# One hybrid decoder layer: the expert stage computed from both whole expert tables instead of gathered rows

## The chip, the cores and the metric

The kernel runs on 1 core of one Trainium2 chip. The metric is the device time of one execution in microseconds (us). An execution computes one layer for 256 prompt tokens and 8 sample tokens; everything is fp32.

## The reference, cut to what matters

A layer is an input projection, two attention mixers, a merge, a layer norm (`h`), an expert stage called PEER, and a last layer norm. The change is in PEER and in how the position biases are made. Cut:

```
q = (h @ wq)                              # 8 heads x 2 halves x 128
s = q . keys                              # per head and half: 128 scores
sv, si = top_k(s, 16)                     # both halves
cand   = sv[0][:, None] + sv[1][None, :]  # 16 x 16 sums
fs, fpos = top_k(cand, 16)                # 16 experts per token and head
eidx   = si[0] * 128 + si[1]              # one of 128 * 128 = 16384 experts
g      = softmax(fs)
act    = gelu(h . u_tab[eidx])            # one dot product of 1024 per expert
out    = sum over heads, picks of (g * act) * v_tab[eidx]
y      = LN2(alpha * h + out)
```

`u_tab` and `v_tab` are 16384 x 1024 fp32, 64 MiB each. Each token uses 8 x 16 = 128 of the 16384 experts. The two mixers add to their scores a bias that depends only on the distance between query and key (a table of 32 buckets).

## The kernel before, in words

Prompt tokens stand in two tiles of 128 partitions (`tt` 0 and 1); the 8 sample tokens are the third (`tt` 2). Each engine has an instruction stream of its own, written out by hand in the order in which it runs; engines meet at semaphores. There is no planner.

**Ahead of PEER.** SP loads tables, `xT` and weight tiles of 512 KB into an 8-slot `ring`; TensorE multiplies the tiles with 264 token columns (L822, then L1015, L1093, L1115). The biases are made on the chip: L810 multiplies a one-hot matrix with the table, the result goes through DRAM (`bias_scr`) and back in shifted form (L493); L966 and L970 do the same for the sample tokens' bias, and L1350 copies it out of PSUM.

**Queries and search.** For each of 16 (head, half) pairs TensorE computes a query tile (L1149, 8 matmuls of 128x128 weights on 264 columns) and its key scores (L1140, 3 matmuls). ScalarE copies both out of PSUM (L721, L725, L727). VectorE's `find` (L1555 to L1600) then finds a head's 16 experts: it has four parts and runs once per tile and head, 17 times in all (8 + 8 for the prompt, 1 for all sample rows). `normalise` (L1607, L1608) makes the softmax weights.

**Expert rows.** A *turn* is 8 gathers. Each gather (L557, GpSimd queue) fetches for each of 128 tokens one row of 8 KB, `u` and `v` of one expert side by side (`peer_uv`), into one of 8 slots of `uv_rows`. VectorE multiplies the `u` half with the token's `h` and adds up (L1619); ScalarE takes gelu of two sums (L740), multiplies with the softmax weight (L746) and writes a diagonal matrix with it (L750); TensorE multiplies the diagonal with the `v` half, two matmuls of 512 columns per slot (L1170 in `add_rows`), into PSUM banks that hold `alpha * h` (`residual`, L1156). Then the slot is free (`v_used`), and GpSimd may issue its next gather. There are 16 gathers per head and tile, 256 for the prompt, and 8 for the sample tokens (L1172).

**The order around it.** TensorE computes six queries first, then one query after every second group of gathered rows until the 16 are done; VectorE runs `find` for a later head between its dot products. `layer_norm` (L1532 to L1542) of tile 0 runs during tile 1; that of tile 1 and of the sample tokens at the end, and SP writes `y` out.

```
for c in range(2):
    row = uv_rows[:, slot, D + c * 512:D + (c + 1) * 512]
    last = mm(ps[:, 4 + 2 * tt + c, :], diag[:, q, s, :], row, start=False, stop=stop)
last.then_inc(v_used, 1)
```

Of the kernel before, what the change touches and what calls it, by code (L numbers as in the profile page):

```python
# [18 lines left out]
F32 = mybir.dt.float32  # L19
U32 = mybir.dt.uint32  # L20
# [64 lines left out]
C_DIAG = C_IDX + 16  # L85
# [69 lines left out]
def hybrid_layer(nc, a):  # L155
    ctx = ExitStack()
    with ctx:
# [3 lines left out]
        def sem(name):  # L161
# [60 lines left out]
        x_flat = x_n[:, :, :].rearrange("p t d -> p (t d)")  # L222
        brev = x_flat[0:16, 0:384]
# [26 lines left out]
        h_rep = feat_r[:, 8192:9216]  # L250

        kv_flat = kv_n[:, :, :, :].rearrange("p t n c -> p (t n c)")
        diag = kv_flat[:, 0:2048].rearrange("p (g s k) -> p g s k", g=GROUPS, s=UNROLL)
# [12 lines left out]
        best = kv_flat[:, 3520:3552].rearrange("p (c k) -> p c k", c=2)  # L266
        bexp = kv_flat[:, 3552:3584].rearrange("p (c k) -> p c k", c=2)
        gsum = sb("gsum", [P, 2])
        nbest = sb("nbest", [P, 2])
        alpha_id = qa_r[:, 0:P]  # L270
        ln_rows = pg_r[:, 0:4096].rearrange("p (n d) -> p n d", n=4)
        gk = sb("gk", [P, 3, P])
        eidx = sb("eidx", [P, 3, P], U32)
        idx_r = sb("idx_r", [P, 2, SLOTS], U32)
        dots = sb("dots", [P, GROUPS, UNROLL])
        gel = sb("gel", [P, GROUPS, UNROLL])
        wts = sb("wts", [P, GROUPS, UNROLL])
# [5 lines left out]
        bias_scr = nc.dram_tensor("bias_scr", (16, SHIFTS, 384), F32).ap()  # L283
# [6 lines left out]
        cst_in, tab_in, oh_in, pt_in, xT_in, x_in = (sem(n) for n in ("cst_in", "tab_in", "oh_in", "pt_in", "xT_in", "x_in"))  # L290
# [3 lines left out]
        brev_mm, brev_sb, bscr_out, bias_in = (  # L294
            sem(n) for n in ("brev_mm", "brev_sb", "bscr_out", "bias_in"))
# [14 lines left out]
        biasd_mm, biasd_sb, qbd_sb, ez_sb, sd_mm = (  # L310
            sem(n) for n in ("biasd_mm", "biasd_sb", "qbd_sb", "ez_sb", "sd_mm"))
# [8 lines left out]
        idx_st, idx_go = sem("idx_st"), sem("idx_go")  # L320
# [13 lines left out]
        oh_rev = feat_r[0:33, 0:384]  # L334
        oh_d = pg_r[0:32, 4096:4096 + PAST]
# [31 lines left out]
        def _(sp):  # L367
            sp.dma_start(tabx[:, :], a["tab_ext"]).then_inc(tab_in, 16)
            sp.dma_start(tabd[:, :], a["tab_dec"]).then_inc(tab_in, 16)
            sp.dma_start(oh_rev, a["onehot"][:, 0:384]).then_inc(oh_in, 16)  # L370
            sp.dma_start(xT_r[:, :], a["xT"]).then_inc(xT_in, 16)
            sp.dma_start(oh_d, a["onehot"][0:32, 384:384 + PAST]).then_inc(oh_in, 16)
            sp.dma_start(cst[:, :], a["consts"]).then_inc(cst_in, 16)
# [7 lines left out]
            for n in range(RING):  # L381
                weight(n)

# [50 lines left out]
            for i, nm in enumerate(("ln1_g", "ln1_b", "ln2_g", "ln2_b")):  # L434
# [14 lines left out]
            sp.wait_ge(h_sb, 3)  # L449
            sp.dma_start(h_scr, x_n[0:NB, 2, :]).then_inc(hs_out, 16)  # L450
            sp.wait_ge(hs_out, 16)
            sp.dma_start(h_rep, h_scr.unsqueeze(1).broadcast_to([NB, TOPK, D])).then_inc(hrep_in, 16)
            sp.wait_ge(sc_sb, 32)
            sp.dma_start(s_scr, scores[0:NB, 4096:6144]).then_inc(ss_out, 16)
            sp.wait_ge(ss_out, 16)
            sp.dma_start(scores[0:ROWS_S, 4096:4352], s_scr.rearrange("b (h k) -> (b h) k", h=NH)).then_inc(ss_in, 16)
            sp.wait_ge(nm_sb, FOUND_S)
            sp.dma_start(g_scr.rearrange("b (h k) -> (b h) k", h=NH), gk[0:ROWS_S, 2, 0:TOPK]).then_inc(gs_out, 16)
            sp.dma_start(e_scr.rearrange("b (h k) -> (b h) k", h=NH), eidx[0:ROWS_S, 2, 0:TOPK]).then_inc(es_out, 16)
            sp.wait_ge(gs_out, 16)  # L460
            sp.wait_ge(es_out, 16)
            with nc.allow_non_contiguous_dma(reason="a small re-layout"):
                for h in range(NH):
                    sp.dma_start(gk_s[:, h:h + 1], g_scr.rearrange("n (h k) -> n k h", h=NH)[:, :, h:h + 1]).then_inc(gks_in, 16)
                    sp.dma_start(eidx_s[:, h:h + 1], e_scr.rearrange("n (h k) -> n k h", h=NH)[:, :, h:h + 1]).then_inc(eis_in, 16)
            sp.wait_ge(y_sb, 1)
            sp.dma_start(a["y_prompt"][0:P, :], x_n[:, 0, :]).then_inc(out_y, 16)
            sp.wait_ge(y_sb, 2)
            sp.dma_start(a["y_prompt"][P:TP, :], x_n[:, 1, :]).then_inc(out_y, 16)
            sp.wait_ge(y_sb, 3)  # L470
            sp.dma_start(a["y_sample"], x_n[0:NB, 2, :]).then_inc(out_y, 16)
            sp.wait_ge(out_y, 48)
# [5 lines left out]
        def _(pool):  # L478
# [3 lines left out]
            pool.wait_ge(brev_sb, 1)  # L482
            pool.dma_start(bias_scr, brev[:, :].unsqueeze(1).broadcast_to([16, SHIFTS, 384])).then_inc(bscr_out, 16)
# [3 lines left out]
            with pool.Fori(0, NPG) as g:  # L487
                load_segment(pool, g, ct_in)
            pool.wait_ge(bscr_out, 16)

            for s in range(P // SHIFTS):
                rows = slice(s * SHIFTS, (s + 1) * SHIFTS)
                pool.dma_start(bias_p[rows, :, :], bass.AP(tensor=bias_scr.tensor, offset=127 - s * SHIFTS,  # L493
                                                           ap=[[383, SHIFTS], [SHIFTS * 384, 16], [1, TP]])).then_inc(bias_in, 16)
            with pool.Fori(NPG, NB * NPG - 2 * (T_MRG // 2)) as g:
                load_segment(pool, g, ct_in)
            pool.wait_ge(w_used, W_MRG)
            pool.memset(qz[:, :, :, :], 0.0).then_inc(qz_zero, 1)
            pool.dma_start(win_k, a["win_kT"].rearrange("b p k -> p b k")).then_inc(winpg_in, 16)
# [41 lines left out]
            def fetch_turn(turn, half, idx_ap):  # L541

                zero = isinstance(turn, int) and turn == 0
                pool.tensor_copy(idx_r[:, half, :], idx_ap).then_inc(idx_st, 1)  # L544
                pool.wait_ge(idx_st, turn + 1)

                pool.sem_inc(idx_go, 1)
                for g in range(TURN_G):
                    if not zero:

                        pool.wait_ge(v_used, turn * SLOTS + (UNROLL * (g + 1) - SLOTS))

                        pool.sem_inc(idx_go, 1)
                    for s in range(UNROLL):
                        slot = g * UNROLL + s
                        off = bass.IndirectOffsetOnAxis(ap=idx_r[:, half, slot:slot + 1], axis=0)
                        pool.indirect_dma_start(uv_rows[:, slot, :], None, a["peer_uv"], off).then_inc(uv_in[slot], 16)  # L557

            def rows_of_head(tt, h):

                pool.wait_ge(e_sb, found(tt, h))

                pool.sem_inc(idx_go, 1)
                for i in range(HEAD_T):
                    fetch_turn(h * HEAD_T + (TURN0[tt] + i), i, eidx[:, tt, bass.ds(h * TOPK + i * SLOTS, SLOTS)])

            for tt in range(2):
                rows_of_head(tt, 0)
                with pool.Fori(1, NH) as h:
                    rows_of_head(tt, h)  # L570
            pool.wait_ge(eis_in, 16 * NH)
            fetch_turn(TURN0[2], 0, eidx_s[:, :])
# [3 lines left out]
        def _(act):  # L576
            act.wait_ge(brev_mm, 1)
            nc.scalar.copy(brev[:, :], ps[0:16, 0, 0:384]).then_inc(brev_sb, 1)


# [18 lines left out]
            act.wait_ge(bscr_out, 16)  # L599
# [96 lines left out]
            def deviation(n):  # L696

                tt = n
                r = P if tt < 2 else NB
# [7 lines left out]
            act.wait_ge(ln_in, 80)  # L707
# [21 lines left out]
            def expert_exps(count, c):  # L729

                r = (P, ROWS_S)[c]
                act.wait_ge(fsub_sb, count)
                nc.scalar.activation(bexp[0:r, c, :], best[0:r, c, :], ACT.Exp, bias=nbest[0:r, c:c + 1],
                                     accum_out=gsum[0:r, c:c + 1]).then_inc(gexp_sb, 1)
# [1076 lines left out]
```

## Time and profile before

| | |
|---|---|
| median of 2 runs | 1208.35 us (1208.27 to 1208.43) |
| the profiled execution's own time | 1208.08 us |
| its span, first to last instruction | 1206.4 us |
| TensorE, weight loads (beside TensorE) | 1003.4 us busy (83%), 559.7 us |
| VectorE, ScalarE, GpSimd | 631.3 us (52%), 333.1 us (28%), 354.0 us (29%) |
| HBM read | 383.68 MB |
| granted TensorE clock, mean | 0.935 of full speed |

Busy shares are averages over stages with different limits; a stage's own limit is seen in the windows over it, in the chain of work that ended last, and in what each engine waits for. The granted clock is given per stretch; 1.00 is 2.4 GHz and 0.50 is 1.2 GHz, and a stretch in between mixes the two.

### The profile page before, as it was taken

To read this page: it belongs to the slowest core of one execution; us is meant where nothing else is said; L and a number is where in the kernel's file an instruction comes from. 1 tells how busy PE (TensorE), PEld (TensorE's weight loads), DVE (VectorE), ACT (ScalarE), POOL (GpSimd) and SP (SyncE) were. 2 spreads that over 40 slices of the span, in tenths; PEclk is the share of its full clock that TensorE was granted. 3 is DMA by queue.
4 is the path that set the end of the run, shared out by engine and by line. 5 is a ranking of instruction groups with operands and counts; after the bars stand their busy time and mean duration, and the time that the engine had idled before them with its cause. 6 is when DMAs were issued, how large, how long until landed. Compare 5 with 4: busy or idle time off the path is not lost.

```text
span 1206.4 us, 14035 instructions
## 1 busy us (share of the span) xinstructions
PE 1003.4 (83%) x3610; PEld 559.7 (46%) x3610; DVE 631.3 (52%) x1586; ACT 333.1 (28%) x1035; POOL 354.0 (29%) x424
## 2 busy tenths in 40 slices
PE   6998899988999997699998687778758776877774
PEld 5885465647566886355553233223323322333220
DVE  0001246533101326655756776788686678677546
ACT  1112123403000012242343234324333443334222
POOL 3320210010110000233434444444424444444540
PEclk9999879989788997799999999999989999899998
DMA  9981378773685772889999999999989999999994
GB/s 328 222 307 64 136 240 245 237 260 122 226 298 183 289 279 88 312 354 365 370 374 401 422 420 422 422 422 398 404 335 401 422 415 422 387 413 422 422 420 189
DMA packets 77655, 387.76 MB, mean 321 GB/s; under 512 B 11615, under 2 KB 14840, under 8 KB 43360
## 3 DMA queue, kind: packets, MB, share of 16 engines
q0 software_dynamic: 44464, 299.56, 62.4%
q1 hardware_dynamic: 29064, 82.85, 20.4%
q10 hardware_dynamic: 4080, 4.78, 1.3%
q8 instruction: 23, 0.38, 0.1%
q14 instruction: 24, 0.20, 0.0%
HBM read 383.68 MB, written 7.66 MB: 324 GB/s over the span
## 4 chain that ended last, share of the span: by engine, by line
PE 51%; DMA 21%; DVE 13%; issue 9%; ACT 4%; POOL 1%; SPq 0%; DVEq 0%; POOLq 0%; ACTq 0%
DMA big<-peer_uv,idx_r 20%; PE ps L1170 15%; PE ps L822 7%; PE ps L1015 5%; DVE big L1619 4%; PE ps L1149 3%; PE ps L1115 2%; PE ps L1093 2%; PE ps L863 2%; PE ps L1063 1%; PE ps L953 1%; PE ps L955 1%; POOL big L557 1%; PE ps L900 1%; ACT kv_n L750 1%
## 5 line engine op out<-in xcount | busy, mean ns | idle before, releaser
L1170 PE MATMUL ps<-big,kv_n 128*128 128x512 f32 x1024 | 490.4, 629 | 144.4 <-ACT kv_n L750 140.0
L557 POOL DMA_INDIRECT big<-peer_uv,idx_r x264 | 283.7, 1075 | 398.9 <-PE ps L1170 341.5
L1170 PEld LDWEIGHTS ps<-big,kv_n 128*128 128x128 f32 x1024 | 196.2, 199 | 431.9 <-issue 219.1
L1619 DVE CUSTOM_DVE_ANT_0 big<-big,x_n 128x1024 f32<-128x1024 f32 x256 | 308.2, 1224 | 166.2 <-DMA big<-peer_uv,idx_r 153.7
L740 ACT ACTIVATE gel<-dots 128x2 f32<-128x2 f32 x132 | 26.8, 203 | 415.1 <-DVE dots L1619 415.1
L750 ACT ACTIVATE kv_n<-cst,wts 128x128 f32<-128x128 f32 (+1 forms) x264 | 90.8, 391 | 4.3
L822 PE MATMUL ps<-xT_r,ring 128*128 128x264 f32 x368 | 84.4, 394 | 1.0 <-DMA ring<-wall 1.0
L822 PEld LDWEIGHTS ps<-xT_r,ring 128*128 128x128 f32 x368 | 71.4, 194 | 14.9 <-ACTq L581 2.3
L1015 PE MATMUL ps<-feat_r,ring 128*128 128x264 f32 x256 | 70.6, 441 | 0.0
L746 ACT ACTIVATE wts<-gk,gel 128x1 f32 (+1 forms) x256 | 61.6, 287 | 13.8 <-PE ps L1170 0.4
L1149 PE MATMUL ps<-xT_r,ring 128*128 128x264 f32 x256 | 62.1, 399 | 2.4 <-ACT xT_r L712 2.4
L1015 PEld LDWEIGHTS ps<-feat_r,ring 128*128 128x128 f32 x256 | 55.7, 221 | 12.1 <-issue 0.9
L1149 PEld LDWEIGHTS ps<-xT_r,ring 128*128 128x128 f32 x256 | 50.0, 197 | 16.1 <-issue 5.4
L1223 DVE COPY kv_n<-ps 128x512 f32<-128x512 f32 x4 | 2.8, 692 | 100.4 <-PE ps L840 100.4
L544 POOL COPY idx_r<-eidx 128x8 uint32 (+1 forms) x32 | 8.1, 254 | 123.5 <-DVEq L1601 123.3
L1455 DVE TENSOR_TENSOR big<-ps,cst 128x128 f32<-128x128 f32 x8 | 2.3, 293 | 72.2 <-PE ps L1076 72.2
L362 POOL DMA_DIRECT2D ring<-pack_kv x16 | 8.7, 545 | 103.3 <-issue 102.7
L344 POOL DMA_DIRECT2D big<-pack_cmp x42 | 22.7, 540 | 41.5 <-issue 41.4
L740 ACT ACT_TABLE_LOAD x23 | 29.5, 1283 | 11.2 <-DVE dots L1619 10.8
L642 ACT ACTIVATE big<-big,small 128x128 f32<-128x128 f32 (+2 forms) x64 | 25.9, 407 | 19.8 <-DVE small L1295 14.4
L863 PE MATMUL ps<-big,ring 128*128 128x512 f32 x64 | 31.0, 612 | 0.0
L1115 PE MATMUL ps<-big,ring 128*128 128x264 f32 x128 | 29.7, 387 | 1.4 <-DVE big L1474 1.4
(297 smaller groups left out, 996.3 us busy)
## 6 DMA issues: line engine op xcount, KB each, us to landing
ring<-wall SPq DMA_DIRECT2D x73, 512.0 KB, 7.6
ring<-pack_kv SPq DMA_DIRECT2D x80, 320.0 KB, 3.5
big<-pack_cmp POOLq DMA_DIRECT2D x42, 128.0 KB, 11.9
ring<-pack_kv POOLq DMA_DIRECT2D x16, 320.0 KB, 5.7
pg_r<-pack_kv SPq DMA_DIRECT2D x16, 320.0 KB, 5.7
pg_r<-pack_kv POOLq DMA_DIRECT2D x16, 320.0 KB, 6.0
big<-peer_uv,idx_r POOLq DMA_INDIRECT x264
win_sample<-win_state SPq DMA_DIRECT2D x1, 4088.0 KB
```

The lines of the kernel that those rows point to most:

```text
L557: pool.indirect_dma_start(uv_rows[:, slot, :], None, a["peer_uv"], off).then_inc(uv_in[slot], 16)
L642: nc.scalar.activation(v, v, ACT.Exp, bias=small[:, 8 * (s % 2) + i:8 * (s % 2) + i + 1], accum_out=small[:, 8 * (s % 2) + 4 + i:8 * (s % ...
L740: nc.scalar.activation(gel[:, q, :], dots[:, q, :], ACT.Gelu).then_inc(gel_sb, 1)
L746: own.loose(nc.scalar.activation(wts[:, q, s:s + 1], weight_of(s), ACT.Copy, scale=gel[:, q, s:s + 1]))
L750: nc.scalar.activation(out, src, ACT.Copy, scale=wts[:, q, s:s + 1]).then_inc(diag_sb, 1)
L822: last = mm(ps[:, j % 2, 0:T], ring[:, j, k * P:(k + 1) * P], xT[:, k, :], start=(k == 0), stop=(k == KD - 1))
L863: mm(ps[:, 4 + 2 * c + g, :].rearrange("p (a n) -> p a n", n=8), w, ct[:, :, c, g, i, :], start=(i == 0), stop=(i == 7))
L1015: last = mm(ps[:, MRG_BANK[i], 0:T], ring[:, W_SLOT[n], k * P:(k + 1) * P], xT2[:, k, :], start=(k == 0), stop=(k == KD - 1))
L1115: last = mm(ps[:, n % 2, 0:T], ring[:, W_SLOT[w], k * P:(k + 1) * P], mT[:, k, :], start=(k == 0), stop=(k == KD - 1))
L1149: last = mm(ps[:, n % 2, 0:T], ring[:, W_SLOT[w], k * P:(k + 1) * P], xT[:, k, :], start=(k == 0), stop=(k == KD - 1))
L1170: last = mm(ps[:, 4 + 2 * tt + c, :], diag[:, q, s, :], row, start=False, stop=stop)
L1619: v.tensor_tensor_reduce(out=uv_rows[:, slot, 0:D], in0=uv_rows[:, slot, 0:D], in1=hrow, scale=1.0, scalar=0.0, op0=ALU.mult, op1=ALU.add, ...
```

## The change

- **The first table, all experts.** The transposed `u` table (`peer_uT`, new input) is streamed by SP in 64 loads of 1 MB (*pairs*: two groups of 128 experts) through four slots that lie over `ring`. For each pair TensorE multiplies both groups with all 256 prompt tokens: 2 x 8 matmuls of 128x128 weights on 256 columns. ScalarE writes gelu of the result into `act_T` (128 experts x 128 groups x 256 tokens), which lies over the arena of most earlier buffers.
- **The square of weights.** Per prompt token GpSimd writes `first_of` (128 picks x 128: where is the pick's first index), VectorE `second_of` (the same for the second index, times the softmax weight), and TensorE multiplies the two: a 128 x 128 matrix with the weights of all 16384 experts of this token. VectorE multiplies a set of 8 tokens of it onto `act_T`. 32 sets.
- **The second table.** `v` is streamed in 64 loads of 1 MB (`peer_v2`); TensorE multiplies `act_T` with it, 8 matmuls of 512 columns per pair.
- **Order.** All 16 queries run before the first pair. `find` no longer stands between dot products; its results are kept in `picked` and `gk` and transposed into `pickT`. Softmax is done once per tile. The sample tokens still gather, 8 times, during the second table.
- **Biases** are handed in ready-made (`bias_p`, `bias_d`) and loaded by GpSimd's queue; L810, L493, L966, L970, L1350 go. `layer_norm` makes two passes over a tile in place of three.

The core of the diff:

```diff
@@ constants
+PAIRS = NH * 8
+DEPTH = 4
+U_ORDER = [*range(0, 42), *range(54, 64), *range(42, 46), *range(50, 54), *range(46, 50)]
+V_ORDER = [62, 63, *range(0, 62)]
+U_STEPS = [("pair", n) for n in range(PAIRS)]
+U_STEPS[59:59] = [("picks", 0), ("picks", 1)]
+EXPS_AT = 55
+SCORES_HELD = {42: 8, 50: 9, 46: 17}
+SET = 8
+SETS = TP // SET
+ROWS_FREE = 34
+LN2_AT = PAIRS + 46
+ADD_AT = {50 + q: q for q in range(TURN_G)}
...
+        act_T = arena[:, 0:PAIRS * 2 * TP].rearrange("p (i t) -> p i t", t=TP)
+        stream = ring[:, :, :].rearrange("p (s e) c -> p s e c", s=DEPTH)
@@ sync
-            sp.dma_start(tabx[:, :], a["tab_ext"]).then_inc(tab_in, 16)
-            sp.dma_start(tabd[:, :], a["tab_dec"]).then_inc(tab_in, 16)
-            sp.dma_start(oh_rev, a["onehot"][:, 0:384]).then_inc(oh_in, 16)
             sp.dma_start(xT_r[:, :], a["xT"]).then_inc(xT_in, 16)
-            sp.dma_start(oh_d, a["onehot"][0:32, 384:384 + PAST]).then_inc(oh_in, 16)
-            sp.dma_start(cst[:, :], a["consts"]).then_inc(cst_in, 16)
...
+            sp.dma_start(cst[:, :], a["consts"]).then_inc(cst_in, 16)
...
+            for p in range(2 * PAIRS):
+                slot = (p + 2) % DEPTH
+                if p < DEPTH:
+                    sp.wait_ge(w_used, W_Q + min(11 + 2 * p, 16))
+                elif p < DEPTH + PAIRS:
+                    sp.wait_ge(up_mm, U_STEPS.index(("pair", p - DEPTH)) + 1)
+                else:
+                    sp.wait_ge(st_used, p - DEPTH - PAIRS + 1)
...
+                source = a["peer_uT"][U_ORDER[p]] if p < PAIRS else a["peer_v2"][V_ORDER[p - PAIRS]]
+                sp.dma_start(stream[:, slot, :, :], source.rearrange("p (e c) -> p e c", e=2)).then_inc(st_in[slot], 16)
@@ gpsimd
+            pool.dma_start(bias_p, a["bias_p"].rearrange("p (h k) -> p h k", h=16)).then_inc(bias_in, 16)
...
+            for g in range(SETS):
+                if g * SET % P == 0:
+                    pool.wait_ge(step_sb, U_STEPS.index(("picks", g * SET // P)) + 1)
+                if g >= 2:
+                    pool.wait_ge(gm_mm, g - 1)
+                for s in range(SET):
+                    t = g * SET + s
+                    pool.tensor_scalar(first_of[:, g % 2, s, :], iota, pickT[:, 0, t:t + 1], None, ALU.is_equal).then_inc(a_sb, 1)
...
+            pool.wait_ge(st_used, ROWS_FREE)
+            for slot in range(SLOTS):
+                off = bass.IndirectOffsetOnAxis(ap=eidx_s[:, slot:slot + 1], axis=0)
+                pool.indirect_dma_start(uv_rows[:, slot, :], None, a["peer_uv"], off).then_inc(uv_in[slot], 16)
@@ scalar
+            for k, (what, n) in enumerate(U_STEPS):
+                act.wait_ge(up_mm, k + 1)
...
+                if pair in SCORES_HELD:
+                    act.wait_ge(e_sb, SCORES_HELD[pair])
+                nc.scalar.activation(act_T[:, 2 * pair:2 * pair + 2, :], ps[:, k % 4, :].rearrange("p (e t) -> p e t", e=2), ACT.Gelu
+                                     ).then_inc(step_sb, 1)
+                if k == EXPS_AT:
+                    expert_exps()
@@ tensor
-            for m in range(2):
-                for c in range(2):
-                    mm(ps[rows_of[m], 4 + 2 * m + c, :], tabd[:, tab_of[m]], oh_d[:, c * 512:(c + 1) * 512], start=True, stop=True)
...
+            for k, (what, n) in enumerate(U_STEPS):
+                if k >= 4:
+                    pe.wait_ge(step_sb, k - 3)
+                if what == "picks":
+                    pe.wait_ge(nm_sb, n + 1)
+                    for c, v in enumerate((*picked, gk)):
+                        last = tp(ps[:, k % 4, c * P:(c + 1) * P], v[:, n, :], ident)
...
+                pe.wait_ge(st_in[slot], 16 * (n // DEPTH + 1))
+                for e in range(2):
+                    for c in range(KD):
+                        last = mm(ps[:, k % 4, e * TP:(e + 1) * TP], stream[:, slot, e, c * P:(c + 1) * P], xT[:, c, 0:TP], start=(c == 0), stop=(c == KD - 1))
+                last.then_inc(up_mm, 1)
+            pe.wait_ge(step_sb, len(U_STEPS))
+            for g in range(SETS):
+                if g >= 2:
+                    pe.wait_ge(hm_sb, g - 1)
+                for s in range(SET):
+                    pe.wait_ge(a_sb, g * SET + s + 1)
+                    pe.wait_ge(b_sb, g * SET + s + 1)
+                    last = mm(ps[:, 2 * (g % 2) + s // 4, (s % 4) * P:(s % 4 + 1) * P], second_of[g % 2][:, s, :], first_of[:, g % 2, s, :], start=True, stop=True)
+                last.then_inc(gm_mm, 1)
+            pe.wait_ge(hm_sb, SETS)
...
+            def add_pair(n, tt):
...
+                for e in range(2):
+                    for c in range(2):
+                        last = mm(ps[:, 4 + 2 * tt + c, :], act_T[:, 2 * pair + e, tt * P:(tt + 1) * P], stream[:, slot, e, c * 512:(c + 1) * 512],
+                                  start=False, stop=n == PAIRS - 1 and e == 1)
...
+            for n in range(PAIRS - DEPTH):
+                add_pair(n, 0)
+                add_pair(n, 1).then_inc(st_used, 1)
+                if n in ADD_AT:
+                    add_rows(ADD_AT[n])
+            for tt in range(2):
+                for n in range(PAIRS - DEPTH, PAIRS):
+                    last = add_pair(n, tt)
+                last.then_inc(y_mm, 1)
@@ vector
+            def second_rows(g):
...
+                if g >= 2:
+                    dve.wait_ge(gm_mm, g - 1)
+                for s in range(SET):
+                    t = g * SET + s
+                    TS(second_of[g % 2][:, s, :], iota, pickT[:, 1, t:t + 1], pickT[:, 2, t:t + 1], ALU.is_equal, ALU.mult).then_inc(b_sb, 1)
...
+            for g in range(SETS):
+                dve.wait_ge(gm_mm, g + 1)
+                part = act_T[:, :, g * SET:(g + 1) * SET]
+                TT(part, part, ps[:, 2 * (g % 2):2 * (g % 2) + 2, :].rearrange("p b c -> p (b c)").rearrange("p (t i) -> p i t", i=P), ALU.mult).then_inc(hm_sb, 1)
+                if g + 2 < SETS:
+                    second_rows(g + 2)
```

## Rows read from the trace of the kernel before

**Rows 1.** Windows: stretch, length, busy (count) of PE, PEld, DVE, ACT, POOL; PEclk, DMA share, GB/s.

```profile
11.00:96.00 85.00, 84.53 (x371) 71.52 (x372) 0.00 (x0) 9.03 (x24) 27.42 (x51) 1.00 0.91 272
143.00:165.00 22.00, 20.14 (x58) 12.89 (x56) 8.88 (x22) 3.49 (x17) 6.97 (x20) 0.50 0.87 325
620.00:800.00 180.00, 143.86 (x323) 59.31 (x323) 129.99 (x338) 62.41 (x200) 79.74 (x83) 0.97 1.01 414
1000.00:1180.00 180.00, 137.59 (x286) 54.38 (x287) 115.64 (x267) 61.39 (x192) 79.80 (x80) 0.95 1.00 415
```

**Rows 2.** Waits, 640 to 1180 us: who waited for whom; us, times, longest.

```profile
DVE big L1619 <- DMA big<-peer_uv,idx_r: 118.3, 93, 3.2
```

**Rows 3.** Group of instructions: shapes xcount | busy us, mean ns | idle before.

```profile
L1170 PE MATMUL ps<-big,kv_n 128*128 128x512 f32 x1024 | 490.4, 629 | 144.4 <-ACT kv_n L750 140.0 <-issue 4.2
```

**Rows 4.** Timeline of TensorE, queries: start, us, instruction xcount.

```profile
464.49 9.79 PE L1149 MATMUL ps<-xT_r,ring 128*128 128x264 f32 x32 [2.39 <-ACT xT_r L712]
...
484.01 3.83 PE L1149 MATMUL ps<-xT_r,ring 128*128 128x264 f32 x16
...
488.52 3.83 PE L1149 MATMUL ps<-xT_r,ring 128*128 128x264 f32 x16
...
493.04 3.70 PE L1156 MATMUL ps<-x_n,qa_r 128*128 128x512 f32 x8
```

**Rows 5.** Chain of work that ended last: start, us, what; one query by itself.

```profile
518.34 3.56 PE ps L1149 x16
```

**Rows 6.** Timeline, start of the kernel.

```profile
3.52 4.22 SPq L379 DMA_DIRECT2D ring<-wall  x8
...
10.82 1.68 PE L822 MATMUL ps<-xT_r,ring 128*128 128x264 f32 x3 [0.95 <-DMA ring<-wall]
```

**Rows 7.** Timeline, the biases for the sample tokens and the scores after them.

```profile
145.27 7.38 PE L966 MATMUL ps<-pg_r,tabd 32*64 32x512 f32 x8
...
153.39 1.22 PE L900 MATMUL ps<-feat_r,big 128*128 128x256 f32 x2
```

**Rows 8.** Timeline of TensorE: a 256-column matmul and the next instruction.

```profile
206.56 0.60 PE L900 MATMUL ps<-feat_r,big 128*128 128x256 f32 x2
207.00 0.38 PE L901 MATMUL ps<-feat_r,big 128*128 128x128 f32 x2
```

**Rows 9.** Timeline, weight loads of consecutive 512-column matmuls; four more lie between.

```profile
1173.31 0.19 PEld L1170 LDWEIGHTS ps<-big,kv_n 128*128 128x128 f32 x1 [0.24 <-issue]
...
1175.45 0.19 PEld L1170 LDWEIGHTS ps<-big,kv_n 128*128 128x128 f32 x1 [0.24 <-issue]
```

**Rows 10.** Prices on VectorE and GpSimd: a timeline row, then groups by shape.

```profile
461.26 2.64 DVE L1508 TENSOR_SCALAR xT_r<-ps,lnT 128x128 f32<-128x128 f32 x8 [2.47 <-PE ps L1128]
...
L1522 DVE TENSOR_SCALAR qa_r<-cst 128x128 f32<-128x128 f32 x1 | 0.2, 206 | 0.0
L1541 DVE TENSOR_TENSOR x_n<-x_n,pg_r 128x1024 f32<-128x1024 f32 x2 | 2.4, 1224 | 0.1
L1540 DVE TENSOR_SCALAR x_n<-ps,stats 128x1024 f32<-128x1024 f32 x2 | 2.7, 1344 | 0.1
L510 POOL COPY big<-feat_r 64x256 f32 x12 | 4.8, 399 | 57.2 <-PE ps L901 56.8
L528 POOL TENSOR_SCALAR xT_r<-feat_r 64x8 f32<-64x8 f32 x8 | 1.9, 238 | 0.7
```

**Rows 11.** Timeline of VectorE: first and last instruction of the first search.

```profile
476.66 0.29 DVE L1563 COPY kv_n<-feat_r 128x256 f32<-128x256 f32 x1 [5.71 <-ACT feat_r L727]
...
488.38 0.17 DVE L1600 CAST eidx<-kv_n 128x16 uint32<-128x16 f32 x1
```

**Rows 12.** Timeline, the last layer norm of a prompt tile and the two last stores.

```profile
1191.26 0.69 DVE L1532 BATCH_NORM_STATS2 stats<-ps 128x6 f32<-128x512 f32 x1
...
1198.31 0.36 SPq L469 DMA_DIRECT2D y_prompt<-x_n  x1
...
1204.18 0.30 SPq L471 DMA_DIRECT2D y_sample<-x_n  x1
```

More of the change, by code:

```diff
@@ L538, in _ @@
                 load_values(pool, (1, 3), b)
[L541 to L570, printed above, removed]
+            pool.wait_ge(h_sb, 3)
+            pool.dma_start(h_scr, x_n[0:NB, 2, :]).then_inc(hs_out, 16)
@@ L804, in _ @@
+            for n in range(3):
+                deviation(n)
         @block.tensor
@@ new lines, in add_rows @@
+            def add_rows(q):
+                for s in range(UNROLL):
+                    pe.wait_ge(diag_sb, q * UNROLL + s + 1)
+                    for c in range(2):
+                        last = mm(ps[0:NB, c, :], diag[:, q, s, 0:NB], uv_rows[:, q * UNROLL + s, D + c * 512:D + (c + 1) * 512], start=False,
+                                  stop=q == TURN_G - 1 and s == UNROLL - 1)
+                    last.then_inc(v_used, 1)
+            for n in range(PAIRS - DEPTH):
[3 more added lines that the diff above has]
+                    add_rows(ADD_AT[n])
@@ L1611, in dot @@
-            def dot(g, q, turn, hrow):
-                if not (isinstance(g, int) and g < GROUPS):
-                    dve.wait_ge(gel_sb, g + (1 - GROUPS))
-                for s in range(UNROLL):
-                    slot = (q % TURN_G) * UNROLL + s
-                    dve.wait_ge(uv_in[slot], turn * 16 + 16)
-                    v.tensor_tensor_reduce(out=uv_rows[:, slot, 0:D], in0=uv_rows[:, slot, 0:D], in1=hrow, scale=1.0, scalar=0.0,
-                                           op0=ALU.mult, op1=ALU.add, accum_out=dots[:, q, s:s + 1]).then_inc(dot_sb, 1)
@@ L1622, in head @@
-            def head(tt, h, before, after, scored=None):
-                for q in range(GROUPS):
-                    if q == 6 and scored is not None:
-                        dve.wait_ge(sc_sb, scored)
-                    for job in before.get(q, ()):
-                        find(*job)
-                    dot(h * GROUPS + (TURN_G * TURN0[tt] + q), q, h * HEAD_T + (TURN0[tt] + q // TURN_G), x_n[:, tt, :])
-                    for job in after.get(q, ()):
-                        normalise(*job)
@@ new lines, in _ @@
+            for slot in range(SLOTS):
+                dve.wait_ge(uv_in[slot], 16)
+                v.tensor_tensor_reduce(out=uv_rows[:, slot, 0:D], in0=uv_rows[:, slot, 0:D], in1=h_rep, scale=1.0, scalar=0.0,
+                                       op0=ALU.mult, op1=ALU.add, accum_out=dots[:, slot // UNROLL, slot % UNROLL:slot % UNROLL + 1]).then_inc(dot_sb, 1)
+            dve.wait_ge(ln2_in, 32)
+            dve.wait_ge(v_used, SLOTS)
+            layer_norm(2, y_sb, ps[0:NB, 0:2, :].rearrange("p a b -> p (a b)"))
@@ L1683 @@
+            for tt in range(2):
+                dve.wait_ge(y_mm, tt + 1)
+                layer_norm(tt, y_sb, ps[:, 4 + 2 * tt:6 + 2 * tt, :].rearrange("p a b -> p (a b)"))
 OUT_SHAPES = {
```

396 lines of the change are left out of this document (144 added, 252 removed).

## The prediction

> **What bounds the kernel now.** I read the windows over the expert stage first. From 620 us to 800 us and from 1000 us to 1180 us the DMA engines are busy all the time at 414 and 415 GB/s, while TensorE is busy for 80% and 76% of these stretches and VectorE for 72% and 64% [rows 1]. The waits then say in which direction it runs: VectorE's dot products wait for gathered rows for 118.3 us [rows 2], and TensorE's row additions, L1170, stand idle for 144.4 us, nearly all behind the diagonals that follow from those dot products [rows 3]. So from about 497 us to the end the gathers set the pace, 264 of 1 MB each. What the change removes is therefore the true limit of this stage. The question is what the work put in its place costs, and on which engine.
>
> One thing has to be seen in the rows of TensorE before anything is multiplied. `add_rows` issues two matmuls per gathered slot, 512 for the 256 prompt slots, and the trace lists L1170 with x1024 [rows 3]; a query is 8 matmuls and stands as x16 [rows 4]. Each fp32 matmul is two records. Counting a record as a matmul would halve every price below.
>
> **The change, part by part, in order of time.**
>
> *Start.* TensorE's first product waits for the first weight tile, issued at 3.52 us and used at 10.82 us [rows 6]. Five of the six loads issued ahead of it leave or move behind. The issue comes some 2 us sooner and 0.75 MB less is in front. I take 3 us off; bounds 0 and 5.
>
> *Biases.* L966 and L970 hold TensorE from 145.27 us until L900 at 153.39 us [rows 7], with nothing beside them that the scores wait for. They go: 8 us off; bounds 3 (if the half clock of that stretch, 0.50 [rows 1], lasts longer) and 10. The ready-made biases are 2 MB and 1 MB on GpSimd's queue, behind segment loads and ahead of the window keys, and are wanted some tens of us later. I cost them at nothing; if that cover is gone, 1 MB at 325 GB/s [rows 1] is 3 us, inside the bounds. Together 11 us, so the queries start at 464.5 - 11 = 453.5 us.
>
> *Queries.* Ten of the 16 no longer run in TensorE's waits for rows but in a row with the others. One query and its key scores take 488.52 - 484.01 = 4.51 us [rows 4]. From the start of the queries to the residual it was 493.0 - 464.5 = 28.5 us for six; now 28.5 + 45.1 + 0.9 (the last key scores, 4.51 less the 3.56 us of the query [rows 5]) + 3.7 (residual) = 78.2 us. The first pair starts at 531.7 us.
>
> *First table.* 64 pairs x 16 = 1024 matmuls of 256 columns. A query's 8 matmuls of 264 columns take 3.56 us in a piece [rows 5], which scaled to 256 columns is 0.432 us each; the one direct row has 207.00 - 206.56 = 0.44 us [rows 8]. I take 0.432, because long runs of one kind are what will run: 442 us (bounds 438, by half of the 512-column price below, and 451, by the direct row), with 1 us for the transposes of the picks and 1 us for the last gelu 444 us. It ends at 976 us. What lies beside it: 64 MiB in 442 us is 152 GB/s, against the 415 shown, with four loads ahead (27 us); gelu of 512 columns comes once in 6.9 us, and the longest pass over twice as many in these rows takes 1.34 us (on VectorE) [rows 10]; the searches take 488.55 - 476.66 = 11.9 us each [rows 11], 17 of them 202 us, and end near 670 us. ScalarE's exps, and the gelu that waits for all searches (pair 46, with later gelus queued behind it and TensorE behind those), come after step 55, near 915 us. That cover is 240 us thick. The four table slots lie over the query weights, but the loads are released while the last queries run.
>
> *Square of weights.* TensorE needs 8 matmuls of 128 columns per set, 0.22 us each by half of the 256-column row: 1.8 us. VectorE needs 8 instructions with two per-token scalars and one product of 1024 elements with PSUM. No row shows the first on SBUF with two scalars. The eight L1508 with a PSUM source take 2.64 us, and the one-scalar L1522 0.206 us, or 1.65 us for eight [rows 10]. The product lies between 1.22 and 1.34 us (L1541, L1540) [rows 10]. So VectorE needs 2.9 to 4.0 us per set, one after the other. GpSimd's 8 comparisons I estimate from L528 (8 columns, 0.238 us) and L510 (256 columns, 0.399 us) at 0.32 us each, 2.6 us per set [rows 10]. The two buffers let the three engines work at once, so VectorE paces it. I take 3.6 us, nearer to the PSUM rows because every instruction here signals a semaphore: 32 x 3.6 = 115 us, bounds 93 and 150 (4.7 us if GpSimd or the strided reads cost more). It ends at 1091 us, and nothing else runs on TensorE meanwhile.
>
> *Second table.* 512 matmuls of 512 columns, exactly as many as L1170 has. Six weight loads in a packed stretch are (1175.45 - 1173.31) / 5 = 0.428 us apart [rows 9], 0.856 us per matmul: 438 us (upper bound 451, at twice the 256-column row). To that come the residual of the sample rows, 1.7 us, their 16 matmuls, 14 us, and some 3 us at the lower clock after the square: 457 us, to 1548 us. The sample rows' chain on GpSimd (two stores, 16 small loads, 8 gathers) is released at pair 34 and wanted at pair 50, about 110 us later: nothing. SP's norm rows sit between table loads, at nothing while four loads are ahead.
>
> *End.* The layer norm after the last matmul took 1198.31 - 1191.26 = 7.05 us, with three passes over the tile [rows 12]; now there are two (1.22 us less, L1541 [rows 10]), and the wait for ScalarE's square root lies under the first (1.3 us less): 4.5 us. The last store was 32 KB, 1206.4 - 1204.18 = 2.2 us [rows 12]; now it is 512 KB, I take 3.8. The span is 1548 + 8.3 = 1556 us.
>
> The profiled execution took 1208.08 us over a span of 1206.4 us, so 1.7 us lie around it; it stands 0.3 us under the median. **Forecast: 1558 us, 29% slower.** In one line: the gathers' stage of 710 us, in which TensorE had 512 matmuls of 512 columns, becomes 1070 us in which it has these again and as much once more.
>
> **A rule weighed.** The 264 columns of a query's matmul take 3.56 / 8 = 0.445 us [rows 5]. The Trainium skill's page "TensorE: Matmul & The Clock Gate" (Back-to-back issue gap) lists 262 cycles for 256 columns and 518 for 512, at 2.4 GHz 0.109 and 0.216 us. By that the two tables would take an estimated 112 + 111 us and the whole 903 us. The rows do not agree: the 0.44 us and 0.856 us found here are four times that, so the table does not hold for fp32 operands.
>
> **The rivals.**
> *A, shared port.* VectorE and GpSimd take turns on the square: 8 x (0.32 + 0.33) + 1.34 = 6.5 us per set, 208 us, 1651 us in all. For it: they write one-hot rows to the same memory at the same time, and the trace never has both dense on SBUF. Against it: nothing in the trace shows them slow each other. The Trainium skill's "GPSIMD Engine Reference" (Specifications) says that GpSimd's SBUF interfaces are shared with VectorE and that they contend when VectorE uses both ports; no run yet shows it.
> *B, clock.* TensorE holds 1.00 over 85 us at 99% busy [rows 1], but never had 440 us of it. If the dense stages got the 0.95 of the window at 1000 us, 880 / 0.95 adds 46 us: about 1604 us.
> *C, the other side: one record per matmul.* If the table products ran as one record instead of two, both tables would take half, 221 + 219 us: 1558 - 440 = 1118 us, faster. It decides from a price below 60% of the rows' (530 of 880 us gives back the 350 us). Against it: the operands are fp32 as in every row, and all of those are doubled. The page's table above is the same case further on, and shares its chance.
> That the change does not do what it says is no rival: each gather for the prompt is gone from the text.
>
> **How the numbers follow.** Forecast 0.80, A 0.10, B 0.08, C 0.02. Lower end: the square at 93 (-22), the start and biases at -15 (-4), the first table at 438 (-4), less the clock's 3: 1558 - 33 = 1525. Upper end: the square at 150 (+35), the dense products at 451 each (+22), start and biases at -3 (+8) give 1623; they will not all fall so, and part of A lies beyond. I give 1525 to 1630, which holds B and leaves out A, C and a little of the forecast. A measurement of this kernel tells 2% from no change. Only C lies under it: faster 0.02, same 0.01 (a price just at C's point), slower 0.97.
>
> **What would show it.** Right: TensorE over 98% busy at clock 1.00 through two stretches of about 440 us, with DMA near 150 GB/s; x2048 records of 256 columns, spaced 0.216 us; the searches done by 700 us; 32 sets between them, 3.6 us apart, with TensorE waiting for VectorE. Wrong: weight loads or table loads that TensorE waits for, a first pair later than 540 us, sets at 6 us, or matmuls at half the price.

## The result, and the profile after

The changed kernel takes 1588.76 us (median of 2 runs, 1588.17 to 1589.35) against 1208.35 us: ratio 1.3148, 95% interval 1.3092 to 1.3205. It is slower, as forecast. The range of 1525 to 1630 us holds the time; the forecast of 1558 us was 31 us too low. The profiled execution took 1588.17 us over a span of 1586.5 us.

Read the stages first. The windows of the kernel after: stretch, length, busy (count) of PE, PEld, DVE, ACT, POOL; PEclk, DMA share, GB/s.

```profile
453.00:532.00 79.00, 78.53 (x362) 62.11 (x363) 60.38 (x224) 16.03 (x51) 1.06 (x2) 0.97 0.33 108
532.00:974.00 442.00, 442.00 (x2053) 389.12 (x2052) 109.11 (x438) 41.55 (x70) 9.90 (x17) 1.00 0.43 150
974.50:1117.50 143.00, 129.48 (x513) 96.36 (x512) 111.13 (x280) 0.60 (x1) 140.13 (x243) 0.78 0.02 8
1118.00:1579.00 461.00, 460.96 (x1060) 198.04 (x1058) 18.41 (x31) 6.39 (x23) 17.98 (x24) 0.99 0.45 160
1579.00:1586.50 7.50, 0.00 (x0) 0.00 (x0) 4.29 (x7) 0.20 (x1) 0.00 (x0) 0.66 0.17 70
```

They are the queries, the first table, the square, the second table with the sample rows, and the last layer norm. In both tables TensorE is busy for the whole stretch at clock 1.00 and 0.99, and the DMA engines are not half busy, where they were busy all the time before [rows 1]. By these windows the bound has gone from the gathers to TensorE. In the square GpSimd is the engine that is hardly ever idle (busy for 140.13 of 143 us).

The groups of the kernel after that answer to L1170 of before [rows 3]: shapes xcount, busy us and mean ns, idle before.

```profile
L1153 PE MATMUL ps<-ring,arena 128*128 128x512 f32 x1024 | 443.8, 596 | 0.0
L1128 PE MATMUL ps<-xT_r,ring 128*128 128x256 f32 x2048 | 442.4, 379 | 0.0
...
L543 POOL TENSOR_SCALAR kv_n<-cst,pickT 128x128 f32<-128x128 f32 x256 | 147.9, 592 | 435.4 <-ACT pickT L734 407.8
```

L1153 is the old work: as many records of the same shape as L1170 had, but packed, with no idle time. L1128 is as much again and new. Both have two records (lines of the trace) per matmul, x2048 for the 1024 of the first table.

The start and the queries in the timeline of the kernel after (start, us, instruction), for [rows 6] and [rows 4]:

```profile
7.58 0.80 PE L772 MATMUL ps<-xT_r,ring 128*128 128x264 f32 x1 [7.58 <-DMA ring<-wall]
...
453.47 3.01 PE L1087 MATMUL ps<-xT_r,ring 128*128 128x264 f32 x6 [2.38 <-ACT xT_r L698]
...
531.68 2.54 PE L1128 MATMUL ps<-xT_r,ring 128*128 128x256 f32 x11
```

The first product is 3.2 us sooner than at 10.82 us, the queries start at 453.47 us, the first pair at 531.68 us.

Two sets of the square in the timeline of the kernel after:

```profile
1037.42 10.97 POOL L543 TENSOR_SCALAR kv_n<-cst,pickT 128x128 f32<-128x128 f32 x19
...
1038.11 4.79 PE L1140 MATMUL ps<-kv_n,xT_r 128*128 128x128 f32 x16
1038.32 1.22 DVE L1621 TENSOR_TENSOR arena<-arena,ps 128x1024 f32<-128x1024 f32 x1 [1.04 <-PE ps L1140]
1039.46 2.44 DVE L1613 TENSOR_SCALAR arena<-cst,pickT 128x128 f32<-128x128 f32 x8
...
1042.94 1.22 DVE L1621 TENSOR_TENSOR arena<-arena,ps 128x1024 f32<-128x1024 f32 x1 [1.04 <-PE ps L1140]
```

One set is 1042.94 - 1038.32 = 4.62 us. VectorE waits 1.04 us in each for TensorE; GpSimd's 19 comparisons follow each other without a gap, 10.97 / 19 = 0.58 us each, eight of them 4.62 us. So GpSimd, which never waits, paces the square, and not VectorE.

### The profile page after: what moved, and what is told of

Same layout as the page of the kernel before. It is cut to its first block, busy times and chain, and to the rows that moved or that the text cites. A ratio compares the mean times of both kernels' runs of the same rounds, so it can differ in the third digit from the quotient of the medians.

```text
span 1586.5 us, 16933 instructions
## 1 busy us (share of the span) xinstructions
PE 1520.8 (96%) x6162; PEld 1039.6 (66%) x6162; DVE 421.2 (27%) x1287; ACT 154.5 (10%) x401; POOL 227.1 (14%) x406
## 4 chain that ended last, share of the span: by engine, by line
PE 86%; POOL 9%; DMA 2%; DVE 2%; SPq 1%; issue 1%; ACT 1%; DVEq 0%; ACTq 0%
PE ps L1153 28%; PE ps L1128 28%; POOL kv_n L543 9%; PE ps L772 5%; PE ps L953 4%; PE ps L1087 4%; PE ps L1053 2%; PE ps L1031 2%; PE ps L813 2%; DMA ring<-pack_kv 1%; PE ps L1001 1%; PE ps L903 1%; PE ps L1162 1%; PE ps L1078 1%; PE ps L905 1%
## 5 line engine op out<-in xcount | busy, mean ns | idle before, releaser
L1153 PE MATMUL ps<-ring,arena 128*128 128x512 f32 x1024 | 443.8, 596 | 0.0
L1128 PE MATMUL ps<-xT_r,ring 128*128 128x256 f32 x2048 | 442.4, 379 | 0.0
L1128 PEld LDWEIGHTS ps<-xT_r,ring 128*128 128x128 f32 x2048 | 389.0, 190 | 53.3 <-issue 0.5
L1153 PEld LDWEIGHTS ps<-ring,arena 128*128 128x128 f32 x1024 | 195.2, 191 | 249.6 <-issue 249.6
L543 POOL TENSOR_SCALAR kv_n<-cst,pickT 128x128 f32<-128x128 f32 x256 | 147.9, 592 | 435.4 <-ACT pickT L734 407.8
L772 PEld LDWEIGHTS ps<-xT_r,ring 128*128 128x128 f32 x368 | 71.1, 193 | 20.0 <-issue 7.6
L1140 PE MATMUL ps<-kv_n,xT_r 128*128 128x128 f32 x256 | 66.1, 387 | 6.4
L1140 PE MATMUL ps<-kv_n,arena 128*128 128x128 f32 x256 | 65.7, 394 | 6.1 <-DVE xT_r L1613 0.7
L953 PE MATMUL ps<-arena,ring 128*128 128x264 f32 x256 | 70.6, 441 | 0.0
L953 PEld LDWEIGHTS ps<-arena,ring 128*128 128x128 f32 x256 | 55.6, 221 | 12.1 <-issue 0.9
L1140 PEld LDWEIGHTS ps<-kv_n,arena 128*128 128x128 f32 x256 | 48.8, 242 | 22.1 <-POOL kv_n L543 14.3
L1087 PEld LDWEIGHTS ps<-xT_r,ring 128*128 128x128 f32 x256 | 49.2, 196 | 13.5 <-issue 2.8
```

The lines of the kernel that those rows point to most:

```text
L543: pool.tensor_scalar(first_of[:, g % 2, s, :], iota, pickT[:, 0, t:t + 1], None, ALU.is_equal).then_inc(a_sb, 1)
L772: last = mm(ps[:, j % 2, 0:T], ring[:, j, k * P:(k + 1) * P], xT[:, k, :], start=(k == 0), stop=(k == KD - 1))
L953: last = mm(ps[:, MRG_BANK[i], 0:T], ring[:, W_SLOT[n], k * P:(k + 1) * P], xT2[:, k, :], start=(k == 0), stop=(k == KD - 1))
L1087: last = mm(ps[:, n % 2, 0:T], ring[:, W_SLOT[w], k * P:(k + 1) * P], xT[:, k, :], start=(k == 0), stop=(k == KD - 1))
L1128: last = mm(ps[:, k % 4, e * TP:(e + 1) * TP], stream[:, slot, e, c * P:(c + 1) * P], xT[:, c, 0:TP], start=(c == 0), stop=(c == KD - 1))
L1140: last = mm(ps[:, 2 * (g % 2) + s // 4, (s % 4) * P:(s % 4 + 1) * P], second_of[g % 2][:, s, :], first_of[:, g % 2, s, :], start=True, sto ...
```

## The experiments

Two theories stand against each other in each place. On the whole change: theory 1 says that it is slower because TensorE's fp32 products cost 880 us with nothing beside them, the rival that the loads or the chain of stages set the pace. On the square: theory 1 says that GpSimd's comparisons simply cost 0.58 us, rival A that VectorE and GpSimd hold each other up.

### Both table products on 16 bits

```
+def high(ap):
+    return ap.bitcast(BF).rearrange("p (c two) -> p c two", two=2)[:, :, 1]
...
-  last = mm(ps[...], stream[:, slot, e, c * P:(c + 1) * P], xT[:, c, 0:TP], ...)
+  last = mm(ps[...], high(stream[:, slot, e, c * P:(c + 1) * P]), high(xT[:, c, 0:TP]), ...)
```

The second table's products were edited in the same way.

> Both table products read only the upper 16 bits of each fp32 operand, as bfloat16 (operands truncated; same matmuls, same columns, same table loads, same order). Theory 1 (the price of fp32 products on TensorE is what the change pays): the two stretches of 442 and 461 us shrink to a quarter, 111 and about 120 us, as far as the table loads let them. At the 414 us x GB/s pace of the gathers, 1.05 MB come every 2.53 us, so the 60 pairs that aren't loaded ahead take 152 us: the first table then ends near 690 us, the square (142.6 us) near 833, the second table with the sample rows near 1005, the whole about 1015 us (1000 to 1045), faster than before. If TensorE fell to its lower clock in the waits, a pair takes 3.5 us and the whole is about 1140 us. Rival (the loads, or the way the stages are chained, set the pace and the products are only stretched to fit): about 1588 us, nothing changes. Rival (what costs is the number of 512-column passes and not the type): about 1588 us as well, but with TensorE still busy all the time.

Measured: 1046.42 us (1043.42 to 1050.03), ratio to the kernel before 0.8662 (0.8626 to 0.8698). Timeline of TensorE in this run, first the first table, then the second:

```profile
603.89 1.98 PE L1133 MATMUL ps<-xT_r,ring 128*128 128x256 bf16 x16 [0.53 <-DMA ring<-peer_uT]
606.37 1.98 PE L1133 MATMUL ps<-xT_r,ring 128*128 128x256 bf16 x16 [0.50 <-DMA ring<-peer_uT]
...
906.84 1.99 PE L1158 MATMUL ps<-ring,arena 128*128 128x512 bf16 x8 [0.51 <-DMA ring<-peer_v]
909.33 1.98 PE L1158 MATMUL ps<-ring,arena 128*128 128x512 bf16 x8 [0.50 <-DMA ring<-peer_v]
```

Sixteen records are now the whole pair, one per matmul: 1.98 us where the fp32 pair takes 442.4 / 64 = 6.91 us. TensorE waits half a microsecond for the next load in each pair, and a pair comes every 606.37 - 603.89 = 2.48 us: the loads have become the bound. Same matmuls, same loads, same order, 542 us less. Both rivals, which expected 1588 us, fall.

The time lies at the end of the expected 1000 to 1045 us, not at 1015. Windows of this run over the two tables and between:

```profile
532.00:690.00 158.00, 124.90 (x1015) 94.66 (x1013) 109.57 (x439) 41.37 (x70) 9.83 (x17) 1.00 0.99 405
690.00:833.00 143.00, 133.22 (x525) 103.37 (x525) 110.15 (x279) 0.78 (x2) 138.21 (x241) 0.73 0.06 25
833.00:1035.00 202.00, 156.32 (x552) 51.33 (x552) 19.62 (x31) 6.39 (x23) 19.31 (x28) 0.92 0.90 362
```

The first table ended at 690 and the square at 833 us, as expected; the second table took 202 us and not 172. At 362 GB/s those are 73 MB, where I had counted the 63 MB of the table that isn't loaded ahead: what the software queue moves for the sample rows (8.94 MB) was left out. At the 421 GB/s of the middle of the stage 73 MB would take some 174 us, about the time expected; the other 28 us lie where the pace falls: to 78 GB/s over the first 12 us, and to 272 GB/s from 1000 to 1020 us, which begins beside the sample rows' products, and 200 GB/s after that.

### Half of the first table's products

```
-  for c in range(KD):
+  for c in range(KD // 2):
```

> The first table's products stay fp32, but only four of the eight blocks of 128 of the contraction are multiplied (the other half of that computation is left out); every load stays. Theory 1 (the price is per fp32 matmul, and the loads of the first table are hidden): 512 matmuls instead of 1024, 221 us less, the whole about 1367 us (1362 to 1375); a pair then takes 3.45 us, still above the 2.48 us that a load took in the run with 16-bit products. Rival (the loads or the chain of stages set the pace): less than 100 us is saved, the whole above 1480 us.

Measured: 1364.98 us in one run, 223.8 us less than the kernel after. The group of the first table in this run:

```profile
L1128 PE MATMUL ps<-xT_r,ring 128*128 128x256 f32 x1024 | 221.3, 380 | 0.0
```

The flag that ends each sum moves to the last of the four blocks. Half the matmuls, half of 442.4 us, and still no idle time, though the loads now have 3.45 us each. The first table costs what its matmuls cost and nothing else.

### Two of eight first rows on ScalarE

```
-  for s in range(SET):                      # GpSimd
+  for s in range(6):
...
+  for s in (6, 7):                          # ScalarE
+      nc.scalar.activation(first_of[:, g % 2, s, :], cst[:, C_IDX:C_IDX + P], ACT.Abs, bias=pickT[:, 0, g * SET + s:g * SET + s + 1], scale=-1.0)
...
+      nc.scalar.activation(first_of[:, g % 2, s, :], first_of[:, g % 2, s, :], ACT.Relu, bias=cst[:, C_ONE:C_ONE + 1], scale=-1.0)
```

TensorE waits for the last two rows of a set on ScalarE instead.

> Two of the eight first rows of each set go from GpSimd's comparison to ScalarE (|index - column|, then max(0, 1 - that)); the same values come out. Theory 1 (GpSimd's own price of 0.58 us per comparison paces the square): 6 comparisons take 3.5 us per set instead of 4.6, VectorE with 3.66 us per set becomes the pace, 3.7 us per set; the square takes 115 to 120 us instead of 142.6 and the whole about 1562 us (1557 to 1568), ratio to the kernel after about 0.983. Rival A (GpSimd is slow because VectorE writes beside it): GpSimd's comparisons get slower still as VectorE gets denser, 0.6 us or more; the set stays over 4 us and the whole over 1570 us. If ScalarE's four passes wait for each other (0.3 us each and the wait between), 1.5 us per set, no bound.

Measured: 1551.83 us (1547.25 to 1557.04), ratio to the kernel before 1.2832 (1.2780 to 1.2884); 37 us below the kernel after, more than the 27 expected. One set of VectorE in the timeline of this run, and GpSimd's comparisons from the third set to the last:

```profile
1038.48 1.21 DVE L1633 TENSOR_TENSOR arena<-arena,ps 128x1024 f32<-128x1024 f32 x1
...
1039.61 2.42 DVE L1625 TENSOR_SCALAR xT_r<-cst,pickT 128x128 f32<-128x128 f32 x8
...
1041.95 1.21 DVE L1633 TENSOR_TENSOR arena<-arena,ps 128x1024 f32<-128x1024 f32 x1
```
```profile
979.52 103.98 POOL L544 TENSOR_SCALAR kv_n<-cst,pickT 128x128 f32<-128x128 f32 x180 [29.89 <-PE ps L1152]
```

VectorE no longer waits, and a set takes 1041.95 - 1038.48 = 3.47 us, 32 x 1.15 = 37 us less. The sum of VectorE's two durations, 3.63 us, is a little more than the set because the records overlap. GpSimd does not wait either: 103.98 / 180 = 0.578 us per comparison, and six of them are the same 3.47 us. So the set has the length that I had predicted (3.6 us), but that VectorE alone paces it is not shown here: both engines are full. What does follow is that GpSimd's price per comparison stays where it was though VectorE is now denser.

### VectorE's rows left out, and GpSimd's rows left out

```
-                if g + 2 < SETS:            # VectorE, first kernel
-                    second_rows(g + 2)
```
```
-            for g in range(SETS):           # GpSimd, second kernel
+            for g in range(2):
```

In each, TensorE's wait for the rows left out stops at the second set, so it multiplies old rows in the other 30.

> VectorE writes its second rows for the first two sets only (the other 30 sets multiply old rows; that part of the computation is left out), so that GpSimd's comparisons run with only one VectorE pass of 1024 elements per set beside them. Theory 1 (own price): a comparison stays at 0.58 us, a set at 4.6 us, the square at 142 us, the whole at 1588 us. Rival A (the two engines hold each other up on the shared memory): a comparison falls below 0.5 us, the set below 4.2 us, the whole below 1575 us.

> GpSimd writes its first rows for the first two sets only (the other 30 sets multiply old rows; that part of the computation is left out), and VectorE does its whole work. Theory 1 (own price): VectorE's row stays at 0.305 us and its product at 1.21 to 1.22 us, a set takes 3.47 us as in the run with ScalarE's help, the square about 111 us, the whole about 1556 us. Rival A (VectorE and GpSimd hold each other up): without GpSimd VectorE's row falls below 0.28 us and the set below 3.2 us, the whole below 1548 us.

Measured without VectorE's rows: 1591.82 us in one run. The timeline of this run:

```profile
1037.64 10.41 POOL L543 TENSOR_SCALAR kv_n<-cst,pickT 128x128 f32<-128x128 f32 x18
...
1041.70 1.22 DVE L1621 TENSOR_TENSOR arena<-arena,ps 128x1024 f32<-128x1024 f32 x1 [3.40 <-PE ps L1140]
...
1046.32 1.22 DVE L1621 TENSOR_TENSOR arena<-arena,ps 128x1024 f32<-128x1024 f32 x1 [3.40 <-PE ps L1140]
```

VectorE idles for 3.40 of 4.62 us, and the comparisons take 10.41 / 18 = 0.58 us as before. GpSimd isn't held up by VectorE's rows; the price is its own. (VectorE's products still ran beside it.)

Measured without GpSimd's rows: 1545.62 us in one run, below the 1556 that theory 1 expected and inside rival A's bounds. The timeline of this run:

```profile
1039.23 1.20 DVE L1621 TENSOR_TENSOR arena<-arena,ps 128x1024 f32<-128x1024 f32 x1
1040.36 2.12 DVE L1613 TENSOR_SCALAR xT_r<-cst,pickT 128x128 f32<-128x128 f32 x8
...
1042.40 1.20 DVE L1621 TENSOR_TENSOR arena<-arena,ps 128x1024 f32<-128x1024 f32 x1
```

Eight rows take 2.12 us where they take 2.42 to 2.44 beside GpSimd, and a set 3.17 us, which is VectorE's own pace. So there is an effect, and it goes one way: VectorE's rows are some 14% longer while GpSimd compares, GpSimd's are not longer while VectorE writes its rows. The kernel after shows the same by itself, in its second set, where GpSimd still waits for a buffer:

```profile
974.57 2.14 DVE L1613 TENSOR_SCALAR xT_r<-cst,pickT 128x128 f32<-128x128 f32 x8 [31.86 <-PE ps L1128]
...
977.37 2.91 POOL L543 TENSOR_SCALAR kv_n<-cst,pickT 128x128 f32<-128x128 f32 x5 [27.58 <-PE ps L1140]
```

Rival A is right on VectorE's side, at 0.30 us per set, and wrong as the cause of the slow square: in the kernel after VectorE has 1.04 us of idle time in each set, more than that.

### The two helpful edits together, and the sample rows on 16 bits as well

> The two edits above together: 16-bit table products (truncated operands) and two of eight first rows on ScalarE. Theory 1: the gains add up, since the square lies alone between the two tables: about 25 to 30 us below the run with 16-bit products alone, near 988 us. Rival (the square's time was partly hidden behind loads): during the square the DMA engines moved next to nothing (0.02 busy), because all four slots were full, so the loads can't run ahead and nothing is given back; if they could, the gain would be lost and the two would be equal.

Measured: 1010.56 us (1007.73 to 1012.31), ratio to the kernel before 0.8350 (0.8321 to 0.8380). It is 36 us below the run with 16-bit products alone, against 37 us for the same edit on fp32 products: nothing is given back. The level is 23 us above the 988 expected, for the reason found with the 16-bit products: the second table again goes at 363 GB/s on the mean, over 201 us.

```
-  mm(ps[0:NB, c, :], diag[...], uv_rows[...], ...)
+  mm(ps[0:NB, c, :], high(diag[...]), high(uv_rows[...]), ...)
```

> To the two edits together (16-bit table products, two of eight first rows on ScalarE) the sample rows' 16 matmuls of 512 columns are also made on the upper 16 bits (truncated operands). In the run with both edits they took 14.4 us of TensorE in a stretch in which table loads fell from 420 to 207 GB/s, because all slots waited for TensorE. If the second table's loads are what ends this stage, the loads go on and the stage ends up to 10.8 us sooner (16 x 0.9 us become 16 x 0.23 us): about 1000 us, 997 to 1006. Rival (TensorE just waits longer for the last loads, because the sample rows' own gathers hold the queues): no change, about 1010 us.

Measured: 1001.85 us (999.97 to 1009.07), ratio to the kernel before 0.8285 (0.8251 to 0.8320), 9 us under the run before it by the medians. The times of the two overlap at their ends (1007.73 us there, 1009.07 us here), so the total alone shows the gain only weakly. The traces show where it lies. The group of the sample rows' products, the second table's matmuls (duration in ns, then first and last start in us) and the window beside the sample rows' products, first in the run before it:

```profile
L1179 PE MATMUL ps<-arena,kv_n 128*8 128x512 f32 x32 | 14.4, 593 | 0.0
L1170 PE MATMUL ps<-ring,arena x512: 385/387/632, 805.3 to 1002.5; 128*128 128x512 bf16 x171
960.00:980.00 20.00, 20.00 (x66) 5.54 (x65) 4.23 (x7) 0.20 (x1) 0.00 (x0) 1.00 0.60 207
```

Then in this run:

```profile
L1179 PE MATMUL ps<-arena,kv_n 128*8 128x512 bf16 x16 | 4.3, 386 | 0.0
L1170 PE MATMUL ps<-ring,arena x512: 385/387/632, 812.4 to 999.4; 128*128 128x512 bf16 x171
960.00:980.00 20.00, 18.98 (x81) 6.70 (x80) 4.23 (x7) 0.20 (x1) 0.00 (x0) 1.00 1.00 398
```

The sample rows' products fell from 14.4 to 4.3 us. Beside them the loads go on, at 398 GB/s where they had fallen to 207, and from its first matmul to its last the second table takes 999.4 - 812.4 = 187.0 us where it took 1002.5 - 805.3 = 197.2. This is the gain that was expected if the second table's loads end the stage; the rival falls. The profiled execution shows only 3 us of it in its total (1009.07 against 1012.08 us), because its first table began some 7 us later (541.2 against 534.3 us); why is not known. This is the fastest of the versions: 17% faster than before, with the operands of these products cut to their upper 16 bits.

## Why the prediction was right, and where its size was off

**The bound.** The step from [rows 2, 3] held: the gathers are gone, and TensorE's price decides. That they set the pace before is read from the rows of that kernel; no run varied them. Seeing that one fp32 matmul leaves two records (x1024 for 512 matmuls [rows 3]) was the step on which the sign hung: at half the price the kernel would have been faster. Half of the products left out gave back half of the stretch, and 16-bit operands nearly three quarters of the time of a matmul.

**Start, biases, queries.** The forecast put the queries at 453.5 us and the first pair at 531.7; they stand at 453.47 and 531.68 us. The timeline of the kernel after, at the first two and the last of 16 steps of the sample tokens' attention:

```profile
154.30 1.18 PE L903 MATMUL ps<-ring,xT_r 128*32 128x512 f32 x8
...
162.35 1.06 PE L903 MATMUL ps<-ring,xT_r 128*32 128x512 f32 x8 [2.52 <-DMA ring<-pack_kv]
...
237.26 1.94 PE L903 MATMUL ps<-ring,xT_r 128*32 128x512 f32 x8 [2.04 <-DMA ring<-pack_kv]
```

The same three in the kernel before:

```profile
165.04 1.32 PE L953 MATMUL ps<-ring,xT_r 128*32 128x512 f32 x8
...
170.64 1.06 PE L953 MATMUL ps<-ring,xT_r 128*32 128x512 f32 x8
...
246.23 1.06 PE L953 MATMUL ps<-ring,xT_r 128*32 128x512 f32 x8 [2.37 <-DMA ring<-pack_kv]
```

At the first, 10.7 us are gained, the start's 3.2 and 7.5 for the biases (8 forecast). At the second it is 8.3, because TensorE is now early and waits 2.52 us for a load that it did not wait for before; it is 9.0 at the last and 11.0 again at the queries (464.49 against 453.47 us). The sum was right, but a small wait of a kind that I had not named came and went in between; that it was gone again at the queries was luck.

**First table.** 444 us forecast, 442.4 measured, 150 GB/s against 152 forecast. Nothing else showed: the searches ended at 660.4 us (670 forecast) and ScalarE's exps at 921 us (915).

**Square of weights: the term that was mis-sized.** 115 us forecast, 1117.8 - 974.6 = 143.2 us measured: 28 of the 31 us. VectorE's price came out near, 4.62 - 1.04 = 3.58 us per set for 3.6, but in part by luck: by itself it is 3.17 us, and 0.3 us of the rest came from GpSimd's work beside it, which the forecast did not have in this term. GpSimd's comparison was the step that failed: from L528 with 8 columns and L510 with 256 [rows 10] I put it at 0.32 us, and it costs 0.58 us. So "VectorE paces it", with TensorE waiting for VectorE, was wrong: GpSimd paces it, and VectorE waits. L510 is a copy; a comparison with a per-partition scalar is another operation; L528, which has a scalar, is a multiplication by one constant and only 8 columns wide; and both work on 64 partitions, not 128. Which of these makes the difference was not tried. The upper bound of 4.7 us per set, named for this case but worked out from no row, holds the measured 4.62, and so did the range.

**Second table.** 457 us forecast, 461.2 measured; a matmul takes 443.8 / 512 = 0.867 us and not the 0.856 of [rows 9]; in it are the first 19 us at a clock of 0.83, for which the forecast had set 3 us aside. **End.** 8.3 us forecast, 7.5 measured.

**Rivals.** A did not decide (0.30 us per set, less than VectorE's wait); B, the clock, did not come: TensorE held 1.00 over 442 us. C did not come: the first table left x2048 records for 1024 matmuls.

**The rule weighed.** With 16-bit operands 16 matmuls of 256 columns take 1.98 us, the last record 0.275 us of it (the group's mean): (1.98 - 0.275) / 15 = 0.114 us apart. The Trainium skill's "TensorE: Matmul & The Clock Gate" (Back-to-back issue gap) lists 262 cycles for 256 columns, at 2.4 GHz an estimated 0.109 us, so its table holds for these operands to 5%. (The 903 us that the prediction worked out from that table should be 901: 1558 - 442 - 438 + 112 + 111.) The Trainium skill's "FP8 and Floating Point Precision" (TensorE Precision Notes) says that true fp32 takes four passes; the trace has two records per matmul, and 0.432 us against 0.114 us are 3.8 to one, so the price agrees with four passes.

## What to carry to other kernels

When gathers that bind a stage are replaced by dense products, price the products from this kernel's own records with this operand type, and count how many records one matmul leaves; that alone gave the sign here. Price each helper operation from a row of the same operation and engine, not from a copy, and where there is none carry the doubled price into the question of which engine paces the loop. Then ask what the dense form needs in precision: the same change with 16-bit products goes from 31% slower to 13% faster, and then the loads are the bound.

## What the runs showed of the hardware

- A GpSimd comparison of 128x128 fp32 with a per-partition scalar takes 0.58 us, against 0.30 us for VectorE's with two scalars beside it (2.42 / 8) and 0.27 us alone (2.12 / 8).
- VectorE's rows are 14% longer while GpSimd compares (2.42 against 2.12 us for eight), GpSimd's comparisons are the same with and without VectorE's rows (0.58 us). The Trainium skill's "GPSIMD Engine Reference" (Specifications) says that GpSimd shares its SBUF interfaces with VectorE, and that they contend when VectorE runs in a two-port mode or has two SBUF inputs. The runs here show a loss on VectorE's side alone; in which mode its rows run, none shows.
- In the square of the kernel after, where TensorE waits for GpSimd's rows again and again, the granted clock was 0.78, a mix of 1.2 and 2.4 GHz. With two rows on ScalarE it was 1.00 over the same stage:

```profile
974.50:1085.00 110.50, 85.35 (x523) 69.72 (x521) 107.60 (x280) 44.64 (x129) 105.24 (x183) 1.00 0.03 11
```

The lower clock cost nothing in the kernel after, since GpSimd's comparisons followed each other without a gap.
